# Causal attention between weight projections: the place of the weight splitting and of one merge in each step

## The edit

In a score step, ScalarE now rounds pieces up to one behind the step's own quarter plus three before it waits for the maximum, and VectorE takes the remainders up to the same piece behind its scaled maximum, before its next step. Before, both did that piece later, ahead of the transposes (ScalarE) and ahead of the outputs or the next scores (VectorE). The merge of a finished SGU panel did both token tiles in the step in which the panel ended; now it does tile 0 there and tile 1 in the next step. The instructions are the same and only their order differs.

```diff
+def quarter_end(s):
+
+    panel, r = QUARTERS[s]
+    return MIXER_PIECES.index(([p[0] for p in PANELS].index(panel), r)) + 1
...
                         t, h0, nh = GROUPS[i]
                         keys = (t + 1) * P
-                        keep_ahead(act, f"sc{i}")
+                        lead_mixer(quarter_end(i) + MIXER_AHEAD)
                         passed(act, "max_made", i + 1)
...
-                def merge(br, n):
+                def merge(br, n, tiles=range(NT)):
 
-                    for t in range(NT):
+                    for t in tiles:
...
+                second_merge = []
                 for kind, i in attention_order():
                     if kind == "quarter":
+                        for n in second_merge:
+                            merge("sgu", n, (1,))
+                        second_merge.clear()
                         if i[0].startswith("br") and i[1] == 3:
-                            merge("sgu", int(i[0][-1]))
+                            merge("sgu", int(i[0][-1]), (0,))
+                            second_merge.append(int(i[0][-1]))
                         continue
...
                         dve.scalar_tensor_tensor(nmx[:, i % 2, 0:nh], mx[:, 0:nh], -1.0, q_scale[:, t, h0:h0 + nh],
                                                  ALU.mult, ALU.mult).then_inc(S["max_made"], 1)
+                        rest_mixer(quarter_end(i) + MIXER_AHEAD)
                         passed(dve, "max_made", i + 1)
```

## The program it belongs to

```python
def causal_attention(q, k, v):                       # 16 heads, blocks of 128 queries
    ...
        sc = jnp.einsum('bqhd,bkhd->bhqk', qi, k).astype(jnp.float32) * scale
        mask = k_pos[None, :] <= q_pos[:, None]
        p = jax.nn.softmax(jnp.where(mask, sc, -jnp.inf), axis=-1)
        return jnp.einsum('bhqk,bkhd->bqhd', p.astype(v.dtype), v)
...
        merged = (g_ssd * (y_ssd @ w_br_ssd[i])
                  + g_sgu * (y_sgu @ w_br_sgu[i])
                  + g_mla * (y_mla @ w_br_mla[i]))
        x = x + merged @ w_out[i]
```

## Where the time went without the edit

| what | value |
|---|---|
| time of the profiled execution | 2020.28 us |
| its span | 2018.5 us |
| PE (matmul) busy | 1949.6 us, 97% |
| DVE (VectorE) busy | 1523.1 us, 75% |
| ACT (ScalarE) busy | 1259.6 us, 62% |
| chain that ended last, by engine | PE 72%, DVE 4%, ACT 2% |
| rounding of mixer pieces, L1409 | 192 times, 197.7 us in all |
| remainders of mixer pieces, L1796 | 192 times, 229.2 us in all |

### Its profile

One profiled execution on the slowest core, in us unless ns is written; L12 is line 12 of the kernel. 1 busy time (PEld: TensorE's weight loads), 2 busy tenths in 40 slices (PEclk: granted clock), 3 DMA queues, 4 the chain that ended last, 5 costly groups with the idle time before them and its releaser, 6 DMA issues.

```text
span 2018.5 us, 24184 instructions
## 1 busy us (share of the span) xinstructions
PE 1949.6 (97%) x9504; PEld 1610.4 (80%) x9504; DVE 1523.1 (75%) x1908; ACT 1259.6 (62%) x1597; POOL 1.2 (0%) x9
## 2 busy tenths in 40 slices
PE   6899999999999999989899999999999999999998
PEld 6678877778879588878778888888888888888787
DVE  6677656654448677556589899898998989889897
ACT  5656555354445555655377677777777767777675
POOL 0000000000000000000000000000000000000000
PEclk9999999999999999999899999999999999999999
DMA  6344414555454344325689899998999989999891
GB/s 225 121 164 151 142 45 171 178 177 181 165 189 144 125 146 155 118 84 211 247 300 375 321 377 345 354 375 321 375 347 348 375 327 375 344 350 375 308 375 62
DMA packets 220037, 497.84 MB, mean 247 GB/s; under 512 B 8630, under 2 KB 14996, under 8 KB 219668
## 3 DMA queue, kind: packets, MB, share of 16 engines
q1 hardware_dynamic: 219924, 496.29, 68.7%
HBM read 495.22 MB, written 1.05 MB: 246 GB/s over the span
## 4 chain that ended last, share of the span: by engine, by line
PE 72%; DVE 4%; ACT 2%; issue 1%; POOLq 0%; DVEq 0%; PEldq 0%; ACTq 0%
PE ps L934 12%; PE ps L936 12%; PE ps L935 12%; PE ps L925 6%; PE ps L927 6%; PE ps L926 6%; PE ps L995 3%; PE ps L997 3%; PE ps L996 3%; PE ps L1292 2%; PE ps L905 1%; PE ps L1304 1%; DVE w_lo L1796 1%; DVE w_lo L1732 1%; PE ps L881 1%
## 5 line engine op out<-in xcount | busy, mean ns | idle before, releaser
L1732 DVE TENSOR_TENSOR w_lo<-piece,w_hi 128x1024 fp32r<-128x1024 f32 (+1 forms) x742 | 855.0, 1213 | 84.9 <-ACT w_hi L1355 84.4
L1355 ACT ACTIVATE w_hi<-piece 128x1024 fp32r<-128x1024 f32 (+1 forms) x742 | 731.8, 1048 | 74.6 <-PE ps L927 37.8
L934 PE MATMUL ps<-w_hi,xg_hi 128*128 128x512 f32 x896 | 354.8, 396 | 3.4 <-POOLq L835 1.8
L1796 DVE TENSOR_TENSOR w_lo<-piece,mixer_hi 128x1024 fp32r<-128x1024 f32 (+1 forms) x192 | 229.2, 1215 | 167.5 <-ACT mixer_hi L1409 166.9
L936 PE MATMUL ps<-w_hi,xg_lo 128*128 128x512 f32 x896 | 349.9, 390 | 0.0
L935 PE MATMUL ps<-w_lo,xg_hi 128*128 128x512 f32 x896 | 349.5, 390 | 0.0
L1409 ACT ACTIVATE mixer_hi<-piece 128x1024 fp32r<-128x1024 f32 (+1 forms) x192 | 197.7, 1049 | 135.5 <-PE ps L997 113.6
L925 PE MATMUL ps<-w_hi,hid_hi 128*128 128x512 f32 x536 | 209.4, 391 | 1.5 <-DVE hid_lo L1772 1.5
L927 PE MATMUL ps<-w_hi,hid_lo 128*128 128x512 f32 x536 | 208.8, 389 | 0.0
L926 PE MATMUL ps<-w_lo,hid_hi 128*128 128x512 f32 x536 | 208.6, 389 | 0.0
L995 PE MATMUL ps<-mixer_hi,hT_hi 128*128 128x512 f32 (+1 forms) x480 | 194.2, 405 | 11.0 <-DVE w_lo L1796 6.7
(11 more groups left out here) (288 smaller groups left out, 2445.4 us busy)
## 6 DMA issues: line engine op xcount, KB each, us to landing
piece<-in_moe_w_gate SPq DMA_DIRECT2D x56, 2048.0 KB, 8.3
piece<-in_moe_w_up SPq DMA_DIRECT2D x56, 2048.0 KB, 8.3
piece<-in_moe_w_down SPq DMA_DIRECT2D x56, 2048.0 KB, 8.5
piece<-in_w_in SPq DMA_DIRECT2D x30, 2048.0 KB, 9.5
piece<-in_ffn_w_gate SPq DMA_DIRECT2D x5, 2048.0 KB, 7.8
piece<-in_ffn_w_up SPq DMA_DIRECT2D x5, 2048.0 KB, 8.0
piece<-in_ffn_w_down SPq DMA_DIRECT2D x5, 2048.0 KB, 8.2
piece<-in_w_br_ssd SPq DMA_DIRECT2D x4, 2048.0 KB, 8.3
```

Source lines behind the costliest of these rows:

```text
L934: pe.matmul(b, a_hi, hi[:, cs_], start=(kk == 0), stop=False)
L1355: act.activation(hi, slots[s][:, at_:at_ + n], ACT.Copy).then_inc(S["hi_made"], 1)
L1732: dve.tensor_tensor(w_lo[s][:, at_:at_ + n], slots[s][:, at_:at_ + n], hi.bitcast(F32), ALU.subtract).then_inc(S["lo_made"], 1)
L1796: dve.tensor_tensor(lo, value, hi.bitcast(F32), ALU.subtract).then_inc(S["mixer_lo_made"], 1)
```

## Forecast, written ahead of the run

TensorE, 97% busy, was taken to bound the kernel, with a VectorE-ScalarE loop setting the attention steps. Idle time 13 plus clock 2.7 less load wait 5 gave about 11 us gained: 2010.5 us, range 2003 to 2017.

## Measured

The edit saved 1.3% of the run time.

The kernel after took 1997.26 us (median of 4 runs, 1994.58 to 2001.02) against 2021.51 us before (median of 4 runs): a ratio of 0.9874, 95% interval 0.9855 to 0.9893. That is 24.2 us, or 1.3%, faster. The forecast was 2010.5 us with a range of 2003 to 2017: the right direction, but less than half of the gain.

What follows compares the result with a forecast made beforehand.

Steps and rivals of the forecast that it cites:

- the loop: Attention steps: rounding and remainder leave the 5.86 us VectorE-ScalarE loop, which falls below TensorE's own work, so TensorE sets the pace.
- The 3.6 us given for the shorter loop: Attention step, mask add to mask add: 5.86 us less rounding 1.04 and remainder 1.23, about 3.6 us.
- the ceiling of 18.4 us: Best case for the attention of both layers: 2 x 6.5 us idle TensorE time plus 5.4 us clock loss.
- a load priced at 5 us: First piece of gate_mla0, asked for one phase earlier: ScalarE may wait, costing 2 to 3 us of TensorE time per layer.
- the clock's 2.7 us: Two 67 us attention stretches at clocks 0.97 and 0.95: half of the 2 and 3.4 us lost comes back.
- TensorE's idle time, 13 us: Two 67 us attention stretches, TensorE busy 60.52 and 60.53 us: 6.5 us idle per layer, all counted as gain.
- the prediction's 5.3 us for TensorE's own step: TensorE's work in one attention step, taken from its busy share: 5.86 x 60.5/67, about 5.3 us.
- The split merge: Merge of a panel over two steps: no longer puts four operations ahead of one output tile; no size of its own.

## Afterwards

### Why the prediction was wrong in size, and where it was right

**Main cause of the measured outcome.** Before, each attention step was one serial loop through VectorE and ScalarE: mask, maximum, exponentials, rounding of a weight piece (1.04 us), remainder (1.23 us), next mask, with TensorE waiting for its turn. With the rounding ahead of the maximum, the remainder is ready to run beside the exponentials. Both leave the loop, which falls below TensorE's own step of 4.97 us. The attention (from the first matmul of the first scores to the first of the last output) fell from 76.47 to 64.45 us in each layer, 24.0 us in all, against 24.2 us of measured gain. With the rounding moved alone the kernel took 1998.76 us, and the attention 64.45 us. With the full change but the remainder held back until the exponentials were done, the kernel took 2006.6 us and the attentions 68.00 and 69.60 us.

**Right: the loop.** The prediction said that the loop would fall below TensorE's own work in a step and that TensorE would then set the pace. One more 1.05 us ScalarE copy in each of the 24 score steps moved the kernel before from 2021.55 to 2048.75 us, and the attention of the kernel after by 0.01 us at most. The 3.6 us given for the shorter loop left out the normalization of an output, 0.42 us and two small operations, which stands in it from the third step on; it did no harm, since each step from the third on came out at TensorE's 4.94 to 5.02 us all the same.

**Wrong: the ceiling of 18.4 us.** The forecast was a gain of 11 us, and 24.2 us came. The loop was right, and three terms of the sum were mis-sized: what hid in TensorE's busy time was counted as nothing and measured 5.6 us, a load priced at 5 us cost nothing, and the clock's 2.7 us were 4.6. The prediction took what the stage could give as TensorE's idle time, 13 us, plus its clock loss, 5.4 us. The attention gave 24.0 us. Over the whole attention of both layers the terms are:

| term | predicted | measured |
|---|---|---|
| idle time of TensorE | 13 | 7.41 + 6.47 = 13.9 |
| clock given back | 2.7 (half of 5.4) | 0.02 x 76.47 + 0.04 x 76.48 = 4.6 |
| stop for the load of gate_mla0 | -5 | 0 |
| TensorE "busy" beyond work and clock | not seen | 139.07 - 128.91 - 4.6 = 5.6 |
| stretches outside the attention | 0 | -0.9 |
| sum | 11 | 23.1 (the difference of the spans; the rounded terms add up to 23.2) |

The clock's 4.6 us are worked out from mean clocks of two digits. The missing term is the fourth. TensorE was busy 139.07 us before and 128.91 us after with the same matmuls. A matmul's row, whose end is modelled by the profile and not measured, is longer than the distance to the next when they flow, as two neighbours in the kernel before show:

```profile
840.44 0.40 PE L995 MATMUL ps<-mixer_hi,hT_hi 128*128 128x512 f32 x1
...
840.68 0.39 PE L996 MATMUL ps<-w_lo,hT_hi 128*128 128x512 f32 x1
```

0.40 us of busy time and 0.24 us of pace: at every stop the part beyond the pace, 0.16 us, counts as busy. The starts of the 369 matmul rows of each attention, taken one by one before against after, bear the two terms out. Of the 10.2 us of busy time lost, 4.6 us lie in the stretches at the lower clock and 3.6 us at TensorE's 22 stops, 0.16 us each. The other 2.0 us are spread over places where the next start came late and no idle time shows. For the same reasons the prediction's 5.3 us for TensorE's own step, taken from the busy share, was too long: with nothing to wait for it is 4.97 us. The Trainium skill warns of this measure (Perfetto Trace Analysis, Identifying the Most-Contended Engine): matmul busy time does not tell well how near its limit TensorE is, because matmuls are pipelined, and the share of the peak FLOPs reached and the busy share of the weight loads should be read instead. Its reason is that pipelined instructions look smaller in the trace; in the rows above they look larger than their pace. On the weight loads this case agrees: the same work took 76.47 us before and 64.45 us after in layer 0, a rate 19% higher. The weight loads' busy share went from 57.29 / 76.47 = 75% to 55.77 / 64.45 = 87%, or up by 16%, and the matmuls' from 90% to 100%, or up by 11%.

**Wrong: 5 us for the load.** The mechanism was there. The prediction took 5 us off because ScalarE, rounding earlier, would wait for the load of the first piece of the panel gate_mla0. That load is issued at 863.83 us in layer 1, and ScalarE now does wait for it, 3.25 us (2.9 us in layer 0), with the exponentials behind; the kernel before has no such wait. The timeline of the kernel after:

```profile
872.97 1.06 ACT L1415 ACTIVATE mixer_hi<-piece 128x1024 fp32r<-128x1024 f32 x1 [3.25 <-DMA piece<-in_w_in]
873.73 1.08 PE L1222 MATMUL ps<-piece,piece 96*128 96x256 f32 x4
873.93 0.58 ACT L1582 ACTIVATE piece<-piece,small 128x256 f32<-128x256 f32 x1
...
877.43 0.60 PE L1227 MATMUL ps<-const,piece 128*128 128x128 f32 x4
```

The exponentials are done at 875.10 us, and the transposes that need them start at 877.43 us: 2.3 us to spare. TensorE lost nothing: the attention is 64.45 us in both layers. A group's transposes come one whole step and one quarter projection after its scores, and the prediction priced a wait of ScalarE as one of TensorE without that distance.

**Wrong: half of the clock.** The prediction expected half of the clock loss back. All of it came back: the granted clock is 1.00 in both attentions, where TensorE no longer stops. In the kernel before, a fall followed the merge, whose four VectorE operations stood ahead of an output tile. Busy time in the two stretches of 4 us there:

```profile
874.00:878.00 4.00, 1.44 (x12) 1.09 (x10) 3.88 (x6) 0.43 (x1) 0.00 (x0) 1.00 0.02 4
878.00:882.00 4.00, 3.47 (x9) 2.81 (x10) 2.23 (x7) 1.77 (x5) 0.00 (x0) 0.62 0.00 0
```

TensorE was busy 1.44 of 4 us, and then ran at a mean clock of 0.62, that is partly at 1.2 GHz in place of 2.4; the first matmul of a quarter, 0.58 us in other steps, took 0.99 us at 879.69. Layer 1 had a second fall that layer 0 had not. TensorE was busy more of the time before it (3.45 us of the 4 us before these):

```profile
890.00:894.00 4.00, 3.00 (x15) 2.64 (x16) 1.33 (x4) 3.97 (x8) 0.00 (x0) 0.82 1.05 387
894.00:898.00 4.00, 4.00 (x19) 3.27 (x18) 3.21 (x7) 1.19 (x3) 0.00 (x0) 0.75 1.00 364
```

Why only one layer had it stays open.

**The split merge.** The prediction counted doing the merge of a panel's two token tiles in two steps as a help without a price of its own. It is worth nothing that these runs can show: alone it gave a ratio of 0.9999 (0.9989 to 1.0008), and without it the rest of the change took 1998.62 us with attentions of 64.46 and 64.45 us.

### What to carry to other kernels

What a stage can give in which TensorE waits for other engines is read from the distance between two starts of the same TensorE operation against that distance where TensorE flows, not from its idle time: here 24 us against 13.9 idle. Look for the serial loop between the helping engines by following one step from an operation to its next self; what one engine does between the other's result and the work that needs it is paid in nearly every step (about 0.94 us for a copy of 1.05 us here). The rounding, moved ahead of the wait, cost nothing here, since ScalarE was idle there. Before pricing a new wait of a helping engine, measure how far behind it the first TensorE instruction stands that needs its result.

### What the runs showed that was not expected

- A loop that is longer than TensorE's step doesn't show at once. With the remainder held back behind the exponentials the loop took up to 5.59 us in its first steps, and TensorE kept 4.94 to 4.99 us up to the sixth step before it slowed. A short stage can hide a loop that a longer one would show.
- Taking away part of a stop can move it: with the merge split alone, TensorE's longest step in layer 1 went from the seventh (8.51 us) to the ninth (8.46 us), and the attention took 76.84 us against 76.48.
- With TensorE full, the order of the others stopped mattering: the kernel after, the rounding moved alone, the change without the split merge, and the change with 12 more ScalarE copies in each layer had attentions of 64.45 or 64.46 us, eight out of eight.
